# Attention's values one round later on other banks, and the next expert's tokens by a gathering DMA and transposes

## The edit

Attention: `values` follows the copies by one round more, with a fourth `PT` buffer; `qb` goes to `side` banks; the second half's sums go to banks 0 and 1 and the heads' transposes to 2 and 3; `heads_T(0)`, `heads_scaled(0)`, `heads_high(0)` and `heads_low(0)` come a round later (`heads_low` at 14); the last `values` goes between the first two products of the output projection.

Experts: all rows of the normalised tokens (XN) are stored once to a DRAM tensor by POOL. TensorE computes with `sel` also each slot's token number; VectorE copies it as an integer, and POOL gathers the 128 rows by an indirect DMA into one half of XN. TensorE transposes the gathered rows after (3,3); ScalarE and VectorE split them at the next two steps. The first expert's tokens are still gathered by matmuls. The selection's transposes and the gate matmuls move from (2,6) to (2,3), and their copies to (2,5). TensorE waits, ahead of each expert but the first, until VectorE has split the gathered tokens.

```diff
+        rows = nc.dram_tensor("expert_rows", (SEQ, D), F32, kind="Internal").ap()
+        slot_token = small[:, 126:127].bitcast(U32)
-        PT = [XN[:, 0, 0:384], XN[:, 0, 384:768], XN[:, 1, 0:384]]
+        PT = [XN[:, n // 2, 384 * (n % 2):384 * (n % 2) + 384] for n in range(4)]
...
-            return {0: 0, 1: 3 if first else 1, 2: 4, 3: 7, 4: 8}[g]
-        USE_Y, USE_X, USE_SEL, USE_LAST_Y = 2, 5, 6, 9
+            return {0: 0, 1: 3 if first else 1, 2: 4, 3: 6, 4: 8}[g]
+        USE_Y, USE_SEL, USE_X, USE_LAST_Y = 2, 5, 7, 9
...
-                        if half == c == 0 and t == 1 and name == "oab":
-                            heads_T(1)
+                        if half == c == 0 and name == "oab":
+                            if t == 0:
+                                values(NH - 1)
+                            else:
+                                heads_T(1)
+                                evacuated(pe, ("p", NH - 3))
...
-                        claim(("o", half, t), outputs)
-                pt, v = PT[h % 3], V[:, :, HD * h:HD * h + HD]
+                        claim(("o", half, t), (outputs, beside)[half])
+                pt, v = PT[h % 4], V[:, :, HD * h:HD * h + HD]
...
-                    ps, b = claim(("heads", half, j), beside)
+                    ps, b = claim(("heads", half, j), outputs)
...
-                yield from project_T_steps("ab", 3, "qb", beside)
+                yield from project_T_steps("ab", 3, "qb", side)
...
-                if i >= 3:
-                    values(i - 3)
-                if i == 12:
+                if i >= 4:
+                    values(i - 4)
+                if i == 13:
                     heads_T(0)
...
-            for h in range(NH - 2, NH):
-                evacuated(pe, ("s", h))
-                evacuated(pe, ("p", h))
+            evacuated(pe, ("s", NH - 1))
+            evacuated(pe, ("p", NH - 2))
...
+                for t in range(T):
+                    last = nc.tensor.matmul(ps[:, 2:3], sel[:, t, :], consts[:, C_TOK + t:C_TOK + t + 1],
                                             start=(t == 0), stop=(t == T - 1))
...
+                def gathered_T():
+                    pe.wait_ge(sem("rows_gathered"), 16 * (i + 1))
+                    for h in range(2):
+                        ps = claim_spare(h, USE_X)
+                        for k in range(4):
+                            kk = P * (4 * h + k)
+                            last = nc.tensor.transpose(ps[:, P * k:P * k + P], XN[:, (i + 1) % 2, kk:kk + P], ident)
+                        last.then_inc(sem(f"spare_full{h}"), 1)
+                coming = choose(i + 1, lambda key: claim_spare({"selT": 0, "gate": 1}[key[0]], USE_SEL))
+                if not first:
+                    for h in range(2):
+                        pe.wait_ge(*spare_free(h, i - 1, USE_X))
...
-                    if g == 2 and s == 6:
-                        for b in range(2):
-                            next(coming)[1].then_inc(sem(f"spare_full{b}"), 1)
+                    if g == 3 and s == 3:
+                        gathered_T()
...
+            pool.wait_ge(sem("xg_ready"), 2)
+            nc.gpsimd.dma_start(rows.rearrange("(t p) n -> p t n", p=P), XN[:, :, :]).then_inc(sem("rows_stored"), 16)
+            pool.wait_ge(sem("rows_stored"), 16)
+            def items(p):
+                for i in range(NE * p, NE * p + NE):
+                    pool.wait_ge(sem("slot_token_ready"), i + 1)
+                    nc.gpsimd.indirect_dma_start(XN[:, (i + 1) % 2, :], None, rows,
+                                                 bass.IndirectOffsetOnAxis(ap=slot_token[:, 0:1], axis=0))\
+                        .then_inc(sem("rows_gathered"), 16)
+            passes(pool, items)
...
-                    if h >= 3:
-                        half, at = divmod(h - 3, NHA)
+                    if h >= 4:
+                        half, at = divmod(h - 4, NHA)
...
-                    if (g, s) == (2, 5):
+                    if (g, s) == (3, GU):
                         for h in range(2):
                             ps = there(h, USE_X)
...
-                    if (g, s) == (2, 8):
+                    if (g, s) == (2, 5):
                         ps = there(0, USE_SEL)
...
-                if i == 11:
+                if i == 12:
                     heads_scaled(0)
-                if i == 13:
+                if i == 14:
                     heads_low(0)
...
-                    if (g, s) == (2, 6):
+                    if (g, s) == (3, GU + 1):
                         for h in range(2):
                             dve.wait_ge(sem("xe_high"), i * 2 + (h + 3))
...
-                    if (g, s) == (2, 9):
+                    if (g, s) == (2, 5):
                         dve.wait_ge(*spare_full(1, i, USE_SEL))
+                        nc.vector.tensor_copy(slot_token, spare[1][:, 2:3]).then_inc(sem("slot_token_ready"), 1)
```

More of the change, by code:

```diff
@@ L57 @@
 CROSS = SQ + 2
-C_ID, C_PERM, C_MA, C_MB, C_RST, C_FREQ, C_TRI, C_ONE, C_SLOT, C_IOTA, C_END = np.cumsum(
-    [0, P, P, 3 * P, 3 * P, SEQ, 1, P, P, P, NE]).tolist()
+C_ID, C_PERM, C_MA, C_MB, C_RST, C_FREQ, C_TRI, C_ONE, C_SLOT, C_IOTA, C_TOK, C_END = np.cumsum(
+    [0, P, P, 3 * P, 3 * P, SEQ, 1, P, P, P, NE, T]).tolist()
 def shape_constants():
@@ L88, in shape_constants @@
     c[:, C_IOTA:C_IOTA + NE] = np.arange(NE)[None, :]
+    for t in range(T):
+        c[:, C_TOK + t] = P * t + np.arange(P)
     onehot = np.zeros((NHB, NHB, SEQ), np.float32)
@@ L721, in _ @@
                     probs_T(i - 2)
-                if i >= 3:
-                    values(i - 3)
-                if i == 12:
+                if i >= 4:
+                    values(i - 4)
+                if i == 13:
                     heads_T(0)
             assert next(pieces, "done") == "done"
-            for h in range(NH - 2, NH):
-                evacuated(pe, ("s", h))
-                evacuated(pe, ("p", h))
+            evacuated(pe, ("s", NH - 1))
+            evacuated(pe, ("p", NH - 2))
+            assert {work.where[key][0] for key in (("s", NH - 1), ("p", NH - 2))} == {WORK, WORK + 2}
             for j in range(2):
@@ L913, in _, with gather_first @@
             nc.tensor.matmul(ps[:, 2 * NE:3 * NE], ones, chosen[1], start=False, stop=True).then_inc(bank_full(b), 1)
-            def gather(nxt, banks):
+            def gather_first(banks):
                 for h in range(2):
@@ L924, in gather, with choose @@
                     yield ("x", h), last
+                yield from choose(0, banks)
+            def choose(nxt, banks):
                 ps = banks(("selT",))
@@ L932, in gather @@
                 for t in range(T):
-                    last = nc.tensor.matmul(ps[:, 0:2], sel[:, t, :], combine[:, t, :, bass.ds(nxt, 1)],
+                    nc.tensor.matmul(ps[:, 0:2], sel[:, t, :], combine[:, t, :, bass.ds(nxt, 1)],
+                                     start=(t == 0), stop=(t == T - 1))
+                for t in range(T):
+                    last = nc.tensor.matmul(ps[:, 2:3], sel[:, t, :], consts[:, C_TOK + t:C_TOK + t + 1],
                                             start=(t == 0), stop=(t == T - 1))
                 yield ("gate",), last
-            pe.wait_ge(sem("xg_ready"), 1)
+            pe.wait_ge(sem("xg_ready"), 2)
             pe.wait_ge(sem("sel_ready"), 1)
-            for key, last in gather(0, lambda key: claim(("first",) + key, side)[0]):
+            for key, last in gather_first(lambda key: claim(("first",) + key, side)[0]):
                 last.then_inc(bank_full(work.where[("first",) + key][0]), 1)
@@ L1004, in scatter @@
                                          start=False, stop=True, skip_group_check=True).then_inc(sem(f"spare_full{t}"), 1)
-                coming = gather(i + 1, lambda key: claim_spare({"x": key[-1], "selT": 0, "gate": 1}[key[0]],
-                                                               USE_X if key[0] == "x" else USE_SEL))
+                def gathered_T():
[10 more added lines that the diff above has]
+                        pe.wait_ge(*spare_free(h, i - 1, USE_X))
                 for g, s in steps_of(first, last):
@@ L1271, in _ @@
                     ps, b = product(act, ("p", h))
-                    nc.scalar.activation(PT[h % 3], ps[:, 0:3 * P], ACT.Copy).then_inc(bank_free(b), 1)
+                    nc.scalar.activation(PT[h % 4], ps[:, 0:3 * P], ACT.Copy).then_inc(bank_free(b), 1)
                 beside_head(i)
```

## What the kernel has to compute

```python
x = x + mixer_ab(rmsnorm(x))      # 8 dilated-window heads, 8 forgetting heads, 64 channels each
x = x + swiglu(rmsnorm(x))        # dense, 2816 hidden
x = x + mixer_c(rmsnorm(x))       # gated linear recurrence, 8 heads of 128x128
h = rmsnorm(x)
top_vals, top_idx = lax.top_k(h @ router, 2)            # 2 of 8 experts a token
gates = softmax(top_vals)
for e in range(8):                                      # 3584 hidden each
    y += combine[..., e:e+1] * ((silu(h @ w_gate[e]) * (h @ w_up[e])) @ w_down[e])
out = rmsnorm(x + y)
```

## Where the time went without the edit

| | us |
|---|---|
| median of 3 runs | 1524.18 (1523.5 to 1524.8) |
| profiled execution, its own time | 1528.8 |
| profiled execution, span of the trace | 1526.9 |
| TensorE busy (share of the span) | 1478.4 (97%) |
| VectorE, ScalarE, GpSimd busy | 1169.9, 977.7, 8.0 |
| bytes moved by DMA | 430.46 MB, 282 GB/s in the mean |

### Profiler output for the unedited kernel

How to read it: one execution, slowest core, us unless ns; L and a number is a source line. 1 busy time by engine, 2 the same in 40 slices (tenths; PEclk the granted TensorE clock), 3 DMA queues, 4 the chain that set the end, 5 groups by cost and what they waited for, 6 DMA issues and landing times. The chain is left out here.

```text
span 1526.9 us, 18688 instructions
## 1 busy us (share of the span) xinstructions
PE 1478.4 (97%) x7699; PEld 1244.9 (82%) x7699; DVE 1169.9 (77%) x1026; ACT 977.7 (64%) x845; POOL 8.0 (1%) x12
## 2 busy tenths in 40 slices
PE   4998999999999899999999999999999999999996
PEld 3887888888988788888888888888888888888885
DVE  4555555555776798898889889889889888988984
ACT  4455544445256586776777677677677677767764
POOL 1000000000000000000000000000000000000000
PEclk9998999999999999999999999999999999999999
DMA  9342365554444399999999999999999999999990
GB/s 319 121 142 75 103 221 174 192 193 155 146 143 150 139 404 361 359 359 374 331 373 365 336 368 355 351 359 358 351 356 371 352 342 376 358 333 379 357 347 32
DMA packets 149438, 430.46 MB, mean 282 GB/s; under 512 B 9897, under 2 KB 32730, under 8 KB 149338
## 3 DMA queue, kind: packets, MB, share of 16 engines
q1 hardware_dynamic: 146560, 427.33, 77.5%
q10 hardware_dynamic: 2786, 1.87, 0.5%
HBM read 428.11 MB, written 1.05 MB: 281 GB/s over the span
## 5 line engine op out<-in xcount | busy, mean ns | idle before, releaser
L1938 DVE TENSOR_TENSOR hi_lo_e<-raw,hi_lo_e 128x2048 fp32r<-128x2048 f32 x168 | 383.3, 2291 | 93.3 <-ACT hi_lo_e L1406 92.3
L1938 DVE TENSOR_TENSOR hi_lo<-raw,hi_lo 128x2048 fp32r<-128x2048 f32 x168 | 381.4, 2288 | 27.7 <-ACT hi_lo L1406 27.6
L1406 ACT ACTIVATE hi_lo_e<-raw 128x2048 fp32r<-128x2048 f32 x168 | 321.9, 1918 | 115.6 <-PE work L530 67.4
L1406 ACT ACTIVATE hi_lo<-raw 128x2048 fp32r<-128x2048 f32 x168 | 321.8, 1918 | 95.3 <-PE work L530 63.3
L528 PE MATMUL work<-hi_lo,xt 128*128 128x512 f32 x776 | 308.4, 397 | 0.7 <-DVE hi_lo L346 0.4
L530 PE MATMUL work<-hi_lo,xt 128*128 128x512 f32 x776 | 303.1, 391 | 0.0
L529 PE MATMUL work<-hi_lo,xt 128*128 128x512 f32 x776 | 302.8, 390 | 0.0
L346 DVE TENSOR_TENSOR hi_lo<-raw,hi_lo 128x2048 fp32r<-128x2048 f32 x69 | 157.8, 2290 | 91.1 <-ACT hi_lo L340 91.0
L340 ACT ACTIVATE hi_lo<-raw 128x2048 fp32r<-128x2048 f32 x69 | 131.5, 1911 | 78.9 <-PE acc L530 40.3
L530 PEld LDWEIGHTS work<-hi_lo,xt 128*128 128x128 f32 x776 | 145.7, 188 | 30.9
L528 PEld LDWEIGHTS work<-hi_lo,xt 128*128 128x128 f32 x776 | 145.9, 188 | 30.2 <-issue 0.8
(11 more groups left out here) (291 smaller groups left out, 1842.2 us busy)
## 6 DMA issues: line engine op xcount, KB each, us to landing
raw<-in_w_gate_moe SPq DMA_DIRECT2D x112, 1024.0 KB, 7.0
raw<-in_w_up_moe SPq DMA_DIRECT2D x112, 1024.0 KB, 7.3
raw<-in_w_down_moe SPq DMA_DIRECT2D x112, 1024.0 KB, 7.3
raw<-in_w_in_c SPq DMA_DIRECT2D x32, 512.0 KB, 4.6
raw<-in_w_in_ab SPq DMA_DIRECT2D x24, 512.0 KB, 9.1
raw<-in_w_gate_ffn SPq DMA_DIRECT2D x22, 512.0 KB, 3.9
raw<-in_w_up_ffn SPq DMA_DIRECT2D x22, 512.0 KB, 5.0
raw<-in_w_down_ffn SPq DMA_DIRECT2D x22, 512.0 KB, 4.4
```

Of the source, the lines that this page charges most:

```text
L1406: nc.scalar.activation(ring_slot(c)[0], raw[:, raw_slot(c), :], ACT.Copy).then_inc(sem("split_hi"), 1)
L1938: nc.vector.tensor_tensor(low_, raw[:, raw_slot(c), :], high_.bitcast(F32), ALU.subtract).then_inc(sem("split_lo"), 1)
```

## Measured

Run time went down by 1.7%.

The changed kernel takes 1500.08 us (median of 4 executions, 1499.77 to 1502.02); the kernel before, run beside it on the same chip, 1524.49 us (4 executions, 1523.5 to 1528.49). The ratio is 0.9834, 95% interval 0.9816 to 0.9853: faster by 24.4 us by the medians. By the ratio it is 25.3 us, between 22.4 and 28.1. The forecast was 1497 us, 27.6 us less in the profiled execution. The profiled executions are 26.8 us apart in span, 1526.9 and 1500.1. So 2 to 3 us of the forecast did not come.

What follows compares the result with a forecast made beforehand. TensorE's own stream was taken to bound the expert stage, holes and low clock to cost attention. 19.2 us from experts plus 8.4 from attention made 27.6: 1501.2 profiled, 1497 forecast for the median; range 1491 to 1506.

Steps and rivals of the forecast that it cites:

- (1 to 4): Expert stage: gathering matmuls and a wait go, transposes and gate matmuls come; 2.45 us per expert, 19.6 for eight.
- The first expert: Start of the expert stage: it keeps its gathering matmuls and pays the added gate matmuls, 0.4 us lost.
- term (4): Expert stage, gate: the wait for VectorE to read gathered tokens from the same bank goes, 0.17 us per expert.
- What is moved stays hidden: Expert stage: moved copies and subtractions keep almost 4 us of room; store and 10 us gather cost nothing.
- (5): Attention start: `qb` on another bank closes holes and avoids low clock behind the first, 4.1 us ahead at head 0.
- (6): Attention up to head 8: later `values` change nothing, gate rows still bound head 8, the 4.1 us stay.
- (7): Attention, head 8 to output projection: waits shrink with `values` a round later, 30.1 to 25.1 us, 5.0 less.
- (8): Output projection: the last `values` moves into it, costing 0.65 us.
- Rival A: Attention: holes move without closing, VectorE and ScalarE set the pace, clock still falls; 1502 to 1505 us, chance 0.17.
- Rival B: Expert stage: the gather is late, TensorE waits 12 us before the transposes eight times, 1593 us; chance 0.06.
- Rival C: Expert stage: DMA becomes the bound at 355 GB/s, 1521 to 1529 us; chance 0.05.
- Rival D: Expert stage: POOL's gathers and VectorE's subtractions delay each other beyond the 8.5 us margin, 1506 to 1515 us; chance 0.05.

Runs made afterwards that it cites:

- e2: The changed kernel with the attention part undone, only the expert part kept: 1507.70 us, ratio 0.9883 to the kernel before.
- e5: The changed kernel with each gather done three times in series, the last releasing TensorE: 1500.24 us, ratio 0.9822 to the kernel before.
- e4: The changed kernel with the token number as a third column of the gate matmuls, the added matmuls dropped: 1495.95 us, ratio 0.9801 to the kernel before.
- e3: The kernel before with only the `qb` projection moved to side banks: 1524.17 us, ratio 0.9980.
- e1: The kernel before with the attention part of the change alone: 1519.59 us against 1526.39, ratio 0.9955.
- e7: The changed kernel with `heads_low(0)` at round 15 instead of 14, behind the last head's maximum: 1497.70 us, ratio 0.9812 to the kernel before.
- e6: The changed kernel with each gather done five times in series, the last releasing TensorE: 1608.85 us, ratio 1.0530 to the kernel before.

## Review

### Why the prediction was right or wrong, point by point

**The expert stage (1 to 4).** Right in mechanism and size: 2.45 us a round were forecast, 2.48 came, in every round of the changed kernel, of e2 and of e5. The transposes take 0.87 (0.88 forecast) and the added matmuls 0.44 by e4 (0.41). The gathering matmuls were not undone alone; for them the sum leaves 2.48 + 0.87 + 0.44 - 0.17 = 3.6 (3.57 forecast). The 0.17 for the wait of term (4) is taken from the rows of before; the table of waits of the changed kernel has none at the gate. One slip stands in the bounds: without any cost of the added matmuls the stage would have given 22.9, not 22.5.

**The first expert.** Forecast 0.4 lost, 0.82 in the pair of traces: 0.44 for the added matmuls, 0.99 for the gathering matmuls (their 32 records took 6.15 us, 5.17 before), less 0.62 at the router. These two are differences of a low clock whose place moves.

**What is moved stays hidden.** As forecast. No idle time of TensorE shows in the stretch of 118 us, which holds the transposes and the next expert's head, and the gather's 8.0 us (10 taken) sit in 28.8 (29 taken). The store landed in 4.6 us, and the rounds behind it are as short as the later ones.

**Attention (5), (6).** The hole went and head 0's lead reached head 8 unchanged, bounded there by the gate rows as said. The size was that of one execution: 1.86 and 0.67 of holes, and 1.5 of low clock (1.7 with what lies behind 74 us) that the trace of before had and e2's did not. So the 4.1 forecast and 4.2 seen in this pair are 2.6 in an execution without that fall. e3's 3.1 us lies between. The prediction took one trace for the kernel, and let its runs differ by under 0.1%; 19 of them differ by 0.5%.

**(7), (8): the failed step.** From head 8 to the output projection 25.1 us were forecast, 5.0 less; 26.74 came in this pair. The 18.9 of TensorE's own work and the holes of 4.12 (5.0 forecast, of them 2.6 before the last probabilities and 2.24 there) are near. What was mis-sized is the low clock: 1.2 us taken, and the 6.8 us at half speed in 125 to 132 cost 3.4; 18.9 + 4.1 + 3.4 is 26.4. Without the low clock the stretch takes 26.9 us before and 23.3 after, against 23.9 worked out for full clock, so the waits closed as the mechanism says. In this pair the clock then was full behind the last `values`, and paid back what the stage lacked, so that attention gave 8.65 against 8.4. That was the luck of the pair. Over the executions of the table, (7) with (8) is 2.5 us, not 4.35, and with 2.6 to 4.2 from (5) attention gives 5.1 to 6.7, with e1's interval of 4.4 to 9.3 around it. (The ratios of e1 and e3 put (7) with (8) at 3.8 us, but their intervals touch.) Against 8.4 that is 1.7 to 3.3 us less, which is the size of the 3.2 by which 24.4 is short of 27.6; the first expert and the way to the end of the span, 0.4 and 0.7 in the pair, are below what the times can separate. That the 3.2 is this, and not noise of the medians, is argued and not shown. With the low clock taken out of all traces attention gives 5.0 to 6.2 us.

**Rival A**, holes that move and don't close, is partly true: those at heads 9 to 12 and before the last probabilities are holes of VectorE and ScalarE, as it said, and the clock falls behind some of them. It is not the outcome, since the holes in all fell. e7 shows where most of the largest came from: `heads_low`, with its wait for ScalarE, ahead of the last mask.

**Rival B**, the late gather, doesn't hold: one gather is 8.0 us and three in a row are still hidden. Its place was right, and so was its rule that what passes the window is waited for, as e6 shows with 41.6 us in a window of 28.8. Its price was 12 us an expert; e6 paid 13.7, as the low clock behind the hole comes on top.

**Rival C**, DMA as the bound, is refuted: 366 GB/s with one gather, 375 over a whole round with three, TensorE busy without a gap in both, and 409 GB/s for 40 us again. The Trainium skill, "DMA: Bandwidth & Descriptors", section "Bandwidth", puts HBM at about 358 GB/s for a core and gives this as a core's share when both cores of an HBM domain stream. Here one core ran, and 366 to 409 GB/s were measured, so the figure was no bound for this kernel.

**Rival D**, POOL and VectorE holding each other up, is refuted as a cost: the 168 subtractions of this form average 2290 ns with the gathers (2291 before), and e5 with three times as many took the same time. Half of its mechanism is there all the same. In e6 the issue at 606.20 was held until the subtraction that was running had ended, and in e4 the first issue took 2.86 us instead of 0.94; but the window has room for 2 us, and the subtractions are not held, as the one at 589.72 shows, which begins 0.15 us into an issue and takes its 2.29. The Trainium skill, "SBUF — State Buffer", section "Who interferes with whom", has a two-input VectorE instruction contend with a GpSimd instruction that reads SBUF. The traces agree for the issue that comes second, and show no delay of the subtraction that comes second.

### What to carry to other kernels

Where TensorE is busy without a gap, count its slots: the expert stage could be read off to 0.03 us a round. Where it has holes, one trace holds one draw of the low clock, and a gain that rests on a fall of it should be split into the part that is always there and the part that the draw gave. Here two traces of the same attention code lay 4.7 us apart, and 0.5 us once the loss to the low clock was taken out by the granted clock of short stretches. And give a transfer its window: a gather of 0.5 MB behind 28.8 us of other work was free even three times over, while waits of 11.35 us in the mean past the window cost 13.7.

### What the runs showed of the hardware

- The same attention code took 448.96 and 444.29 us in two executions. The stretches at 1.2 GHz stand near the holes but not behind the same ones: 71, 132 and 146 us in the trace of before, 131 alone in that part of e2's. They took 6.8 us in the one and 1.7 in the other.
- An indirect DMA of 128 rows of 4 KB, issued by GpSimd while weights move at 366 GB/s, takes 0.94 us of POOL and lands in 8.0 us; five in series, each behind the other's end, took 8.3 each.
- Such an issue that begins while VectorE runs a subtraction of two SBUF inputs ends about 0.8 us after it, up to 2.86 us in all (e4); the subtraction keeps its 2.29 us, and also where it begins inside an issue.
- A float32 matmul of 3 columns costs what one of 2 does: four records take 0.36 us to the next start in both.
- After a hole of 12.73 us the clock stayed at 1.2 GHz for 5.5 us of work, 2.6 us on top of the wait; behind six holes of 11.6 to 12.8 us it cost 1.4 to 2.9.
